# Retention kernel: projections of a slice and of the samples move from PSUM banks 0 and 1 to banks 2 and 3

## The chip, the cores and the metric

The kernel is one program that runs on all 8 cores of one Trainium2 chip (two dies of four cores). Each core takes one of the 8 prompts (2048 tokens) and 16 of the 128 sample sequences (4 tokens each, 64 tokens in all). The cores do not exchange data. The metric is the device time of one execution in microseconds, which is that of the slowest core.

## What is computed

The reference is one step of a two-layer decoder. Layer 0 mixes tokens by retention, layer 1 by sliding-window attention, and a SwiGLU block follows each. The change lies in the retention layer alone. Cut to what matters, with 4 heads, keys of 256, values of 512 and chunks of 128 tokens:

```
proj = rms_norm(x) @ w_in          # q, k (256 per head), v, g (512 per head)
q, k = rope(q), rope(k) / 16
# per head and chunk of 128 tokens, S is the head's 256 x 512 state
scores = (q @ k.T) * decay
o      = scores @ v + q_dec @ S
S_new  = gamma**C * S + k_dec.T @ v
y      = (silu(g) * rms_norm(o)) @ w_out
x      = x + y
```

The sample sequences go through the same mixer with one chunk of 4 tokens each and a state of their own, which is read from memory, updated and written back (128 states of 256 x 512 floats for a head over the whole chip, 16 a head and core).

## The kernel before

All five engines run streams that are written out by hand; each wait is a semaphore wait in front of an instruction. There is no scheduler: the order on an engine is that of the calls.

**The retention stage** is a loop over k = 0 to 63, head h = k // 16 and chunk c = k % 16, on the matrix engine in `pe_ret` (the same loop stands in `act_ret`, `pool_ret`, `dve_ret`). A group g = k // 4 is four chunks, for which q and k are projected together, as a *slice* of 512 tokens: `pe_slice`, L467, 8 matmuls for each of two halves. `slices(k)` places the k slice of the next group at k % 4 == 1 and its q slice at k % 4 == 2 (and both of group 1 at k == 3), while there is a next group: 29 values of k have one.

In one k the matrix engine does, in this order: the chunk's scores (L573, bank 4), the g projection of the next chunk (L490, bank 5 or 6), the v projection of the next chunk (L490, bank 4), the *state product* of one sample (`pe_state`, L589 and L593, banks 0 and 1; it stands between g and v where no slice came just before), some transposes (L499, L507), the chunk's own state product (L680, banks 2 and 3, "kv"), the output product (L690, L694), the out-projection of an earlier chunk (`pe_y`, L522, banks 0 and 1), then the slice if there is one, then at k = 2, 19, 35, 51 the samples' q and k (`pe_sqk`, L467 with 64 columns) and at k = 4, 20, 36, 52 the samples' v and g (`pe_svg`, L546).

**What frees a bank** is kept in `self.freed`, and `claim` waits for it before the first matmul that writes there. Banks 0 and 1 after the out-projection are freed by `dve_x` (L1000, the residual addition, one instruction per bank), after the sample's state product by `dve_s0` (L963). Banks 2 and 3 after kv are freed by `dve_sf` (L991; L988 for the first chunk of a head). A slice's banks are freed by the rotary products `dve_rope` (L943 and L944), and those of `pe_svg` by the four operations of `act_svs` (L751 to L755 on ScalarE).

**VectorE's order** in one k is: the second half of the previous k's slice (L943, L944), the masked scores `dve_stm` (L951, which frees bank 4 for the v projection), `dve_s0`, `dve_sf`, in head 3 a norm's transposed copy (L447), the sample's pads (L977, L978), `dve_x` twice, `dve_gated` (L1011), and the first half of this k's slice. At k = 20, 36, 52 there is `dve_osum` (L1016) ahead of the pads, and at the start of the next k `dve_gs` (L1021) ahead of `dve_stm` and `dve_sstm` (L956); from k = 5, 21, 37, 53 bank 4 is freed for v by `dve_sstm`.

Of the kernel before, what the change touches and what calls it, by code (L numbers as in the profile page):

```python
# [89 lines left out]
SQK = {(2, 19, 35, 51)[h]: h for h in range(RH)}  # L90
# [6 lines left out]
def slices(k):  # L97

    g, cc = k // 4, k % 4
    if k == 3:  # L100
        return [("k", 1), ("q", 1)]
    if k > 3 and g < 15 and cc in (1, 2):
        return [("kq"[cc - 1], g + 1)]
    return []

def outs(k):

    if k < 4:
        return []
    return [2 * (k - 4), 2 * (k - 4) + 1] if k < 7 else [k - 1]  # L110
# [79 lines left out]
class Mega:  # L190
# [433 lines left out]
    def pe_ret(self, q):  # L624
        q.wait_ge("cid", 16)
        for t in range(4):
            self.pe_nt(q, 0, t, 4 + t)
        self.pe_slice(q, "q", 0, (0, 1))
        self.pe_slice(q, "k", 0, (2, 3))
        self.pe_tokens(q, "v", 0, 4)  # L630
        self.claim(q, 6)
        self.pe_ktr(q, 0, 6)
        self.pe_tokens(q, "g", 0, 5)
        for k in range(NK):
            h, c = divmod(k, NT)
            g, cc = k // 4, k % 4
            bg, bt = (6, 5) if k % 2 == 0 else (5, 6)
            qb = self.qr[g % 2]
            c0 = cc * 128
            m = SAMPLES.get(k)  # L640

            late = bool(slices(k - 1)) or k in SFIRST
            if k != 4:
                self.pe_ret_scores(q, k)
            if k + 1 < NK:
                self.pe_tokens(q, "g", k + 1, bg)
            if m is not None and not late:
                self.pe_state(q, m, 0)
            if k + 1 < NK:
                self.pe_tokens(q, "v", k + 1, 4)  # L650
            if m is not None and late:
                self.pe_state(q, m, 0)
            if k == 4:
                self.pe_ret_scores(q, k)

            self.claim(q, bt)

            if k == 4:
                self.pe_ktr(q, k, bt, 6)
            if k + 1 < NK and k != 3:  # L660
                self.pe_ktr(q, k + 1, bt)
            if k in SKT:
                self.pe_sktr(q, SKT[k], bt)
            if k - 2 in SLAST:
                self.pe_sotr(q, SLAST.index(k - 2), bt)
            if k:
                self.pe_otr(q, k - 1, bt)

            if k - 2 in SLAST:
                self.freed[bt] = ("act_sotg", SLAST.index(k - 2) + 1)  # L670
            elif k in SKT:
                self.freed[bt] = ("act_sktok", 3 * SKT[k] + 3)
            elif k + 1 < NK and k != 3:
                self.freed[bt] = ("act_ktok", k + 2)

            q.wait_ge("act_ktok", k + 1)
            q.wait_ge("act_vc", k + 1)
            self.claim(q, 2, 2)
            for hf in range(2):
                ins = q.e.matmul(self.ps(2 + hf), lhsT=self.ktok[k % 2][:, hf * 128:(hf + 1) * 128], rhs=self.vc[k % 2], start=True, stop=True)  # L680
            ins.then_inc(self.S["pe_kv"], 1)
            self.freed[2] = self.freed[3] = ("dve_sf", k + 1)
            if h == RH - 1 and c >= 3:
                self.pe_nt(q, 1, c - 3, 4)
            if 7 <= k <= 9:
                self.pe_nt(q, 0, k + 5, 4)

            q.wait_ge("dve_stm", k + 1)
            self.claim(q, bg)
            ins = q.e.matmul(self.ps(bg), lhsT=self.sTm[k % 2], rhs=self.vc[k % 2], start=True, stop=c == 0)  # L690
            if c:
                q.wait_ge("act_sb", 15 * h + c)
                for hf in range(2):
                    ins = q.e.matmul(self.ps(bg), lhsT=qb[:, hf, c0:c0 + 128], rhs=self.Sb[:, hf, :], start=False, stop=hf == 1)  # L694
            ins.then_inc(self.S["pe_o"], 1)
            self.bank["o", k] = bg
            self.freed[bg] = ("dve_gated", k + 1)
            for kk in outs(k):
                self.pe_y(q, kk, 0)

            if k <= 5:
                for i, t in enumerate(NORMS.get(k, ())):
                    self.pe_nt(q, 0, t, (7 if k < 5 else 4, 0)[i])
            if k == 9:
                self.pe_nt(q, 0, 15, 4)
            for i, (what, gg) in enumerate(slices(k)):
                self.pe_slice(q, what, gg, ((0, 1), (7, 4))[i])
            if k in SQK:
                self.pe_sqk(q, SQK[k], 0, 1)
            if k + 1 in SFIRST:  # L710
                hh = SFIRST.index(k + 1)
                self.pe_svg(q, hh, 0 if hh else 7)
            if k - 3 in SLAST:
                self.pe_sy(q, SLAST.index(k - 3), 0)

# [1331 lines left out]
```

## Time and profile before

| | |
|---|---|
| median of 3 runs | 2034.21 us (2030.99 to 2180.35) |
| the profiled execution: device time | 2032.88 us |
| its span, on the slowest core (core 6) | 2031.3 us |
| spans of the eight cores | 2012.5 to 2031.3 us |
| granted clock of TensorE, mean of a core | 0.978 to 0.983 of full speed |
| retention stage | about 22 to 760 us of the span |
| feed-forward blocks and attention | about 760 to 2031 us |

The profile is of one execution. A row of a timeline gives the start, the duration, the engine and line, and in brackets how long the engine had been idle before it and what it waited for. A matmul's duration includes a tail that overlaps the next matmul: eight matmuls of 512 columns take 1.89 us from first start to last end, each lasts 0.38 us, and so one follows the other after about 0.216 us.

### The profile page before, as it was taken

To read this page: it belongs to the slowest core of one execution; us is meant where nothing else is said; L and a number is where in the kernel's file an instruction comes from. 1 tells how busy PE (TensorE), PEld (TensorE's weight loads), DVE (VectorE), ACT (ScalarE), POOL (GpSimd) and SP (SyncE) were. 2 spreads that over 40 slices of the span, in tenths; PEclk is the share of its full clock that TensorE was granted. 3 is DMA by queue.
4 is the path that set the end of the run, shared out by engine and by line. 5 is a ranking of instruction groups with operands and counts; after the bars stand their busy time and mean duration, and the time that the engine had idled before them with its cause. 6 is when DMAs were issued, how large, how long until landed. Compare 5 with 4: busy or idle time off the path is not lost.

```text
span 2031.3 us, 31185 instructions; the slowest of 8 cores (2012.5 to 2031.3 us)
## 1 busy us (share of the span) xinstructions
PE 1886.2 (93%) x10850; PEld 869.7 (43%) x10850; DVE 1028.1 (51%) x1528; ACT 732.8 (36%) x1201; POOL 346.0 (17%) x543
## 2 busy tenths in 40 slices
PE   5799999999989979999999996899988999999998
PEld 2344344444444434444444443444443444444444
DVE  2466566666656754333334456566652434333444
ACT  3554454554456641111111144566655111111110
POOL 3332222222222310000000013232330000000000
PEclk9899999999999999999999998999998999999999
DMA  8545744655562671533204202100033330330104
GB/s 162 145 99 114 159 114 117 154 136 124 128 146 89 149 176 21 81 77 63 41 7 68 42 1 40 24 1 1 1 48 45 63 63 2 62 55 8 32 11 161
DMA packets 103832, 153.89 MB, mean 76 GB/s; under 512 B 6464, under 2 KB 56640, under 8 KB 103616
## 3 DMA queue, kind: packets, MB, share of 16 engines
q0 software_dynamic: 59920, 59.91, 20.6%
q1 hardware_dynamic: 42672, 89.87, 14.0%
q8 instruction: 92, 1.51, 0.3%
q10 hardware_dynamic: 1088, 2.10, 0.3%
q14 instruction: 60, 0.49, 0.1%
HBM read 167.08 MB, written 48.76 MB: 106 GB/s over the span
## 4 chain that ended last, share of the span: by engine, by line
PE 79%; DVE 7%; issue 6%; ACT 3%; DMA 3%; POOL 1%; DVEq 0%; ACTq 0%; SPq 0%; POOLq 0%
PE PS L1157 30%; PE PS L1200 15%; PE PS L490 10%; PE PS L467 6%; PE PS L1460 3%; PE PS L1393 3%; PE PS L522 3%; DMA R<-w_ret_out 1%; PE PS L1381 1%; DVE R L447 1%; DVE R L1644 1%; DVE R L963 1%; DVE R L1000 1%; PE PS L589 1%; PE PS L1422 1%
## 5 line engine op out<-in xcount | busy, mean ns | idle before, releaser
L1157 PE MATMUL PS<-R 128*128 128x512 bf16 (+1 forms) x3520 | 666.1, 344 | 0.5 <-DVE R L1688 0.5
L1157 PEld LDWEIGHTS PS<-R 128*128 128x128 bf16 x3520 | 302.6, 98 | 348.0 <-issue 13.9
L1165 ACT ACTIVATE R<-PS 128x512 bf16<-128x512 f32 (+1 forms) x220 | 114.8, 522 | 761.2 <-PE PS L1157 761.1
L1200 PE MATMUL PS<-R 128*128 128x512 bf16 x1408 | 339.3, 384 | 9.9 <-DVE R L447 8.7
L1180 DVE TENSOR_TENSOR R<-R,PS 128x512 bf16<-128x512 bf16 (+1 forms) x220 | 130.5, 593 | 423.7 <-PE PS L1157 386.8
L1213 DVE TENSOR_TENSOR R<-R,PS 128x1024 f32<-128x1024 f32 x192 | 234.5, 1221 | 156.5 <-PE PS L1200 155.6
L490 PE MATMUL PS<-R 128*128 128x512 bf16 x1024 | 243.0, 384 | 2.1 <-DVE R L951 1.1
L1200 PEld LDWEIGHTS PS<-R 128*128 128x128 bf16 x1408 | 135.0, 99 | 169.3 <-issue 21.3
L467 PE MATMUL PS<-R 128*128 128x512 bf16 (+1 forms) x640 | 129.4, 359 | 18.9 <-DVE R L447 9.7
L490 PEld LDWEIGHTS PS<-R 128*128 128x128 bf16 x1024 | 94.1, 99 | 115.4 <-issue 25.0
L963 DVE SCALAR_TENSOR_TENSOR R<-R,PS 128x1024 f32<-128x1024 f32 x64 | 78.2, 1221 | 122.3 <-PE PS L593 122.2
L522 PE MATMUL PS<-R 128*128 128x512 bf16 x512 | 122.3, 382 | 9.8 <-DMA R<-w_ret_out 4.4
L725 ACT ACTIVATE R<-PS 128x512 bf16<-128x512 f32 x64 | 38.1, 595 | 177.3 <-PE PS L490 176.9
L393 POOL DMA_DIRECT2D R<-w_ffn_in x24 | 21.8, 912 | 465.8 <-PE PS L1157 462.7
L991 DVE SCALAR_TENSOR_TENSOR R<-R,PS 128x1024 f32<-128x1024 f32 x60 | 72.9, 1215 | 48.1 <-PE PS L680 48.1
L467 PEld LDWEIGHTS PS<-R 128*128 128x128 bf16 x640 | 54.7, 102 | 93.7 <-issue 45.4
L447 DVE TENSOR_TENSOR R<-PS,R 128x1024 bf16<-128x1024 bf16 (+1 forms) x68 | 80.1, 1187 | 28.6 <-PE PS L437 14.6
L1000 DVE TENSOR_TENSOR R<-R,PS 128x512 f32<-128x512 f32 x128 | 85.4, 680 | 12.4 <-PE PS L522 11.6
L427 ACT ACTIVATE R<-R 128x1024 bf16<-128x1024 f32 (+1 forms) x68 | 77.6, 1147 | 26.8 <-POOL R L421 26.6
L437 PE MATMUL PS<-R 128*128 128x128 bf16 (+1 forms) x544 | 43.9, 229 | 41.7 <-ACT R L427 35.8
L522 PEld LDWEIGHTS PS<-R 128*128 128x128 bf16 x512 | 47.1, 98 | 81.2 <-issue 32.4
L1547 ACT ACTIVATE R<-PS 128x1024 bf16<-128x1024 f32 x62 | 62.0, 1024 | 48.0 <-PE PS L1422 47.8
(162 smaller groups left out, 1993.9 us busy)
## 6 DMA issues: line engine op xcount, KB each, us to landing
R<-state SPq DMA_DIRECT2D x64, 512.0 KB, 5.4
ss_out<-R SPq DMA_DIRECT2D x64, 512.0 KB, 3.7
R<-w_ffn_in POOLq DMA_DIRECT2D x16, 1024.0 KB, 12.9
R<-xp SPq DMA_DIRECT2D x16, 512.0 KB, 7.3
R<-w_ret_in POOLq DMA_DIRECT2D x8, 1024.0 KB, 13.7
R<-w_ffn_out POOLq DMA_DIRECT2D x8, 1024.0 KB, 9.7
yp<-R SPq DMA_DIRECT2D x16, 512.0 KB, 2.7
R<-w_ffn_in POOLq DMA_DIRECT2D x8, 768.0 KB, 9.9
```

The source lines that it names most:

```text
L427: q.e.activation(out=self.hb[j % 2][0:n, :], in_=self.X[0:n, t, :], func=AF.Copy, scale=self.nst[0:n, j % 2, 1:2]).then_inc(self.S["act_nc ...
L447: q.e.tensor_tensor(out=self.HT[:, :, t * 128:t * 128 + n], in0=self.psb(self.bank["nt", j])[:, :, 0:n], in1=self.gainT[:, gi, :].unsqueez ...
L467: ins = q.e.matmul(dst, lhsT=w[:, dc, oc * 128:(oc + 1) * 128], rhs=self.HT[:, dc, tok0:tok0 + n], start=dc == 0, stop=dc == 7)
L490: ins = q.e.matmul(self.ps(b), lhsT=self.HT[:, dc, c * 128:(c + 1) * 128], rhs=self.W[name][:, dc, :], start=dc == 0, stop=dc == 7)
L522: ins = q.e.matmul(self.ps(b + hf), lhsT=self.out_in(k)[:, ec, :], rhs=self.W[name][:, ec, hf * 512:(hf + 1) * 512], start=ec == 0, stop=e ...
L963: q.e.scalar_tensor_tensor(out=v, in0=v, scalar=g4[m // NB], in1=self.ps2(b), op0=ALU.mult, op1=ALU.add).then_inc(self.S["dve_s0"], 1)
L1000: q.e.tensor_tensor(out=xv, in0=xv, in1=self.ps(b + hf), op=ALU.add).then_inc(self.S["dve_x"], 1)
L1157: ins = q.e.matmul(self.ps(bb)[:, 0:n], lhsT=w[:, dc, u * 128:(u + 1) * 128], rhs=self.HT[:, dc, tok0:tok0 + n], start=dc == 0, stop=dc == 7)
L1165: q.e.activation(out=self.sgl[i % 2][:, 0:n], in_=self.ps(self.bank["unit", i])[:, 0:n], func=AF.Silu).then_inc(self.S["act_fs"], 1)
L1180: q.e.tensor_tensor(out=self.aT[k % 2][:, u, 0:n], in0=self.sgl[i % 2][:, 0:n], in1=self.ps(self.bank["unit", i] + 1)[:, 0:n], op=ALU.mult ...
L1200: ins = q.e.matmul(self.ps(b + hf), lhsT=a[:, u, tt * 128:(tt + 1) * 128], rhs=w[:, u, hf * 512:(hf + 1) * 512], start=u == 0, stop=u == G ...
L1213: q.e.tensor_tensor(out=xv, in0=xv, in1=self.ps2(b), op=ALU.add).then_inc(self.S["dve_fx"], 1)
```

## The change

Three calls in `pe_ret` get other banks. The first slice of a k goes to banks 2 and 3 in place of 0 and 1, and so do the samples' q and k. The samples' v and g of heads 1 to 3 go to bank 2 in place of 0. Banks 2 and 3 are those of kv, the chunk's own state product.

```diff
             for i, (what, gg) in enumerate(slices(k)):
-                self.pe_slice(q, what, gg, ((0, 1), (7, 4))[i])
+                self.pe_slice(q, what, gg, ((2, 3), (7, 4))[i])
             if k in SQK:
-                self.pe_sqk(q, SQK[k], 0, 1)
+                self.pe_sqk(q, SQK[k], 2, 3)
             if k + 1 in SFIRST:
                 hh = SFIRST.index(k + 1)
-                self.pe_svg(q, hh, 0 if hh else 7)
+                self.pe_svg(q, hh, 2 if hh else 7)
```

No instruction is added, removed or moved; VectorE, ScalarE, GpSimd and the DMA queue of SP have the same instructions with the same waits. What differs is the waits in front of matmuls. On the matrix engine, around the k slice of one group (the k with k % 4 == 1), from the out-projection (L522) to the next k's kv (L680), before:

```order
329 L522 MATMUL PS<-R 128x512 [waits act_otg,dve_s0]
330 L522 MATMUL PS<-R 128x512 x7
331 L467 MATMUL PS<-R 128x512 [waits w6,dve_x]
332 L467 MATMUL PS<-R 128x512 x7
333 L467 MATMUL PS<-R 128x512 [waits dve_x]
334 L467 MATMUL PS<-R 128x512 x7
...
343 L593 MATMUL PS<-R 128x512 [waits dve_rope]
344 L593 MATMUL PS<-R 128x512
...
348 L680 MATMUL PS<-R 128x512 [waits dve_sf]
```

and the same place of the change:

```order
319 L522 MATMUL PS<-R 128x512 [waits act_otg,dve_s0]
320 L522 MATMUL PS<-R 128x512 x7
321 L467 MATMUL PS<-R 128x512 [waits w6,dve_sf]
322 L467 MATMUL PS<-R 128x512 x15
...
331 L593 MATMUL PS<-R 128x512 [waits dve_x]
332 L593 MATMUL PS<-R 128x512
...
336 L680 MATMUL PS<-R 128x512 [waits dve_rope]
```

The slice no longer waits for the two residual additions (`dve_x`) but for `dve_sf`; the sample's state product waits for `dve_x` in place of `dve_rope`, and kv for `dve_rope` in place of `dve_sf`.

## Rows read from the trace of the kernel before

**Rows 1.** The page: its span, and the busy time of each engine.
```profile
span 2031.3 us, 31185 instructions; the slowest of 8 cores (2012.5 to 2031.3 us)
PE 1886.2 (93%) x10850; PEld 869.7 (43%) x10850; DVE 1028.1 (51%) x1528; ACT 732.8 (36%) x1201; POOL 346.0 (17%) x543
```

**Rows 2.** Busy time by stretch: PE, PEld, DVE, ACT, POOL, granted clock, DMA share, GB/s.
```profile
93.00:720.00 627.00, 589.48 (x3256) 259.08 (x3255) 403.35 (x711) 334.36 (x568) 170.02 (x253) 0.99 0.52 126
```

**Rows 3.** Waits of the matrix engine from 93 to 720 us: total, times, longest.
```profile
PE PS L467 <- DVE R L1000: 8.3, 19, 1.1
PE PS L589 <- ACT R L720: 5.3, 3, 3.4
PE PS L546 <- DVE R L1000: 5.0, 3, 1.8
PE PS L467 <- DVE R L447: 5.0, 2, 2.7
```

**Rows 4.** The slices' group in the list of lines, same stretch: busy, idle before.
```profile
L467 PE MATMUL PS<-R 128*128 128x512 bf16 (+1 forms) x544 | 108.4, 353 | 14.2 <-DVE R L1000 8.3 <-DVE R L447 5.0
```

**Rows 5.** Timeline of PE and DVE around a k slice (k % 4 == 1).
```profile
300.75 1.89 PE L522 MATMUL PS<-R 128*128 128x512 bf16 x8
302.72 3.61 PE L467 MATMUL PS<-R 128*128 128x512 bf16 x16
306.17 0.28 PE L573 MATMUL PS<-R 128*128 128x128 bf16 x2
310.90 0.59 PE L680 MATMUL PS<-R 128*128 128x512 bf16 x2
...
300.36 1.22 DVE L991 SCALAR_TENSOR_TENSOR R<-R,PS 128x1024 f32<-128x1024 f32 x1
301.90 0.67 DVE L1000 TENSOR_TENSOR R<-R,PS 128x512 f32<-128x512 f32 x1
307.05 0.68 DVE L944 SCALAR_TENSOR_TENSOR R<-PS,R 128x512 f32<-128x512 f32 x1
307.65 0.28 DVE L951 TENSOR_TENSOR R<-PS,R 128x128 bf16<-128x128 f32 x1
```

**Rows 6.** The same around a q slice (k % 4 == 2).
```profile
255.72 1.89 PE L522 MATMUL PS<-R 128*128 128x512 bf16 x8
257.86 3.61 PE L467 MATMUL PS<-R 128*128 128x512 bf16 x16 [0.25 <-DVE R L1000]
...
257.04 1.36 DVE L1000 TENSOR_TENSOR R<-R,PS 128x512 f32<-128x512 f32 x2
```

**Rows 7.** The same around a slice of head 3.
```profile
620.69 1.89 PE L522 MATMUL PS<-R 128*128 128x512 bf16 x8
623.71 3.61 PE L467 MATMUL PS<-R 128*128 128x512 bf16 x16 [1.13 <-DVE R L1000]
...
624.08 0.74 DVE L1011 SCALAR_TENSOR_TENSOR R<-PS,R 128x512 bf16<-128x512 f32 x1
```

**Rows 8.** Timeline of PE, DVE and ACT around the samples' v and g, k = 20.
```profile
276.76 1.89 PE L522 MATMUL PS<-R 128*128 128x512 bf16 x8
280.43 1.92 PE L546 MATMUL PS<-R 128*64 128x512 bf16 x16 [1.79 <-DVE R L1000]
282.44 3.62 PE L490 MATMUL PS<-R 128*128 128x512 bf16 x16
287.32 0.59 PE L680 MATMUL PS<-R 128*128 128x512 bf16 x2
...
284.29 0.59 ACT L755 ACTIVATE R<-PS 64x512 bf16<-64x512 f32 x1
...
282.98 0.21 DVE L956 TENSOR_TENSOR R<-PS,R 64x64 bf16<-64x64 f32 x1
```

**Rows 9.** PE in the timeline, the g and v projections after k = 52.
```profile
614.09 3.80 PE L490 MATMUL PS<-R 128*128 128x512 bf16 x16
```

**Rows 10.** Busy time by stretch: the slice after a stall of 2.3 us, k = 5.
```profile
116.90:122.00 5.10, 5.10 (x17) 1.99 (x18) 1.80 (x3) 0.00 (x0) 0.00 (x0) 0.68 0.95 103
```

## The prediction, made before the changed kernel was run

> **What bounds the kernel now.** I first read the page. The matrix engine is busy 93% of the span and no other engine over 51% [rows 1], so the time is matrix work plus the holes in it, and a change of waits can at most take holes away. Next the busy time by stretch: from 93 to 720 us, where the loop of retention is in its steady form, PE is busy 589.5 of 627 us at a granted clock of 0.99 [rows 2]. Some 37 us are holes there. Then the waits in that stretch: the largest is L467, the slices and the samples' q and k, behind L1000, the residual addition: 8.3 us in 19 waits; L546, the samples' v and g, waits 5.0 us in 3 for the same line [rows 3]. The change takes both away. The slices' 5.0 us behind L447 are a wait for normed tokens that they read, not for a bank, and stay. So do the 5.3 us for sample states (L720) [rows 3].
>
> **The slices.** How long is one hole? Here two readings differ. The idle column gives 0.25 us at a q slice [rows 6]. But a matmul lasts 0.38 us in the trace and the next follows after 0.216 (eight: 7 x 0.216 + 0.38 = 1.89), so 0.16 us of each stall lie under the tail of the last matmul. From start to start: the out-projection begins at 255.72 and eight matmuls take 8 x 0.216 = 1.72, so the slice could begin at 257.44; it begins at 257.86, **0.42 us late** [rows 6]. At a k slice: 300.75 + 1.72 = 302.47 against 302.72, **0.24 us late**, though the trace names no wait [rows 5]. That it is one is seen on VectorE: L1000 for bank 0 ends at 301.90 + 0.67 = 302.57 and the slice begins 0.15 later; at the q slice the first L1000 ends near 257.04 + 0.67 = 257.71, again 0.15 before the slice. In head 3, L447 stands ahead of L1000: 620.69 + 1.72 = 622.41 against 623.71, **1.29 us late** [rows 7].
>
> The places: 29 values of k have a slice and four the samples' q and k. At k = 3 and 5 and 9 the slice needs tokens whose norm is later than the bank, and k = 2 is the same case: nothing gained. That leaves 29. All holes in front of L467 in this stretch come to 14.2 us by the idle column, 5.0 of it behind L447 [rows 4]; so 9.2 are left, and with the hidden 0.16 for each of 29 that is 9.2 + 4.6 = **13.8 us**.
>
> The Trainium skill, page "Perfetto Trace Analysis", section "Identifying the Most-Contended Engine", holds that matmul busy time is no good measure of the distance to the limit, because matmuls are pipelined. By busy time and idle column these places would be worth 9.2 us, by start to start 13.8; the rows agree with the rule, since the 0.24 us at the k slice have no idle entry at all.
>
> Is anything left of the hole? The slice now waits for L991. It starts at 300.36 and lasts 1.22, done at 301.58, while the slice may start at 302.47 [rows 5]: 0.9 us of cover. A wait that is met costs nothing: L573 waits for a semaphore too and starts at 306.17, exactly 16 x 0.216 after the slice's 302.72 [rows 5]. I take zero; the bound from above is that hole of 0.24 at each of 29 places if it were no wait, 7.0 us, against which the 0.15 us on VectorE speaks.
>
> **What waits instead.** kv (L680) of the next k waits for the slice's second rotary product. That ends at 307.05 + 0.68 = 307.73, kv starts at 310.90: 3.2 us of cover [rows 5]. It moves with the slice, so the cover stays. The sample's state product waits for L1000 of the previous k, which stands on VectorE ahead of L944 (307.05), while the product comes after g and v. Free. The tight place is another: the v projection of the next chunk needs bank 4, freed by L951 behind that second rotary product. The slice starts at 302.72; v starts after it, two scores and eight g matmuls, 302.72 + 3.45 + 0.11 + 1.73 = 308.01; L951 ends at 307.93 [rows 5]. Only 0.08 us of cover. Does VectorE keep up when the slice comes earlier? It starts the slice's second half when the slice ends, and must then be through with L1011 and the first half. In head 3, the worst: L1011 ends near 624.08 + 0.67 = 624.75, the first half takes 2 x 0.6, so 625.95; the slice, now from 622.41, ends at 622.41 + 3.45 + 0.16 = 626.02 [rows 7]. It keeps up by 0.1 us; elsewhere L1000 and L1011 come 0.9 us earlier against the slice. So the 13.8 stand; if head 3 lost 0.1 us at its five places it would be 0.5 us.
>
> **The samples' v and g.** At k = 20 the out-projection ends its issue at 276.76 + 1.72 = 278.48, L546 starts at 280.43: 1.95 us of hole [rows 8]. It goes: bank 2 is freed by L991. But what comes next is fixed elsewhere. The second v projection needs L956, which ends at 282.98 + 0.21 = 283.19, behind a chain over ScalarE, GpSimd and VectorE that does not depend on L546. Before, v starts at 282.44 + 1.72 = 284.16. Now it could start at 282.21 and must wait until about 283.3. So **0.87 us** are gained, at k = 20 and at 36 alike. At k = 52 v already waits for L956: 16 matmuls take 3.80 in place of 3.61 [rows 8, 9]. There nothing is gained. Sum: 2 x 0.87 = **1.7 us**. Bounds: 0 and the whole holes, 5.0 + 3 x 0.16 = 5.5 us. The last of the four operations of ScalarE that now free bank 2 for kv ends at 284.29 + 0.59 = 284.88, no later than before, and kv, now from 287.32 - 0.87 = 286.45, has 1.6 us of cover [rows 8].
>
> **Sum.** 13.8 + 1.7 = 15.5 us. The profile's own execution took 2032.9 us, 1.6 more than its span; so 2017.4 for it, and 2018.7 against the median of the runs, which is 1.3 higher. I say **2018**. Nothing after 760 us changes, and the loads of weights and states are issued at the same k, so they move along; of the places where the loop waits for w_ret_out and for states, none has a slice between the issue of the load and its use but for the states, where at most one (0.4 us) at three waits is lost.
>
> **The rivals.**
> 1. *Absorbed.* The loop has other chains in it (VectorE's L951 with 0.08 us of cover, states that arrive late: 5.3 us in 3 waits [rows 3]). If the earlier slice runs into L951 and loses the 0.24 at each of 29 places, 7.0 of the 15.5 us go: 8.5 gained, 2025. If nothing at all is gained, 2034. For it: the thin cover. Against: the cover is set by the end of the slice, and moves with it. 17 in 100, at about 2026.
> 2. *More than forecast.* The samples' v and g give the whole 5.5 us: 13.8 + 5.5 = 19.3, 2015. The granted clock could add something: after the 2.3 us stall at k = 5 the sixteen matmuls ran at 0.68 [rows 10], 5.2 us in place of 3.6. The stalls that go away are all under 2 us and no low stretch follows them (the slice after 1.13 us takes 3.61 [rows 7]). 10 in 100, at 2013 to 2015.
> 3. *Slower: VectorE falls behind at bank 4.* The slice no longer waits for VectorE, and so nothing holds the matrix engine back to it. If VectorE comes one L1011 (0.67 us) later to the second rotary product than I reckon, L951 is late by 0.6 beyond its cover at 29 places: 17 us lost against 15.5 gained, 2036. It decides from a lateness of about 0.6 us. Against: in head 3 alone is the reckoned slack as small as 0.1; elsewhere it is about 0.4 or more [rows 5, 7]. 4 in 100 that it ends above 2034.
> 4. *The change does nothing*, because the order of PSUM banks isn't what holds the slice. The 0.15 us from the end of L1000 to the slice's start at two kinds of places speaks against it. Under 2 in 100, 2034.
>
> **How the numbers follow.** The forecast has 67 in 100. Its own range: the bounds of the v and g (2014.9 to 2020.4), and about 2 us either way for the runs (2031.0 and 2034.2 are the lowest and the median of before), 2013 to 2023. To reach 8 in 10 I take in rival 1's partial loss and most of rival 2: 2011 to 2028. A measurement of this kernel can tell some 2% from no change, 41 us; no case reaches that. Faster by over 2% 0.01, within 2% 0.97, slower by over 2% 0.02 (what I can't see, most of it clocks).
>
> **What the changed profile would show.** Right: no wait of L467 or L546 behind L1000; L467 exactly 1.72 us after L522 at k and q slices and in head 3; L680 without waits; L490 at k = 21 and 37 with about 1 us behind L956; the loop's stretch shorter by 15 us and the rest as long. Wrong: L490 behind L951 at many k (rivals 1 and 3), L467 still 0.24 late after L522 (then the k slice's hole was no wait and 7 us fall out), or a granted clock that falls below 0.98.

## The result, and the profile after

| | before | after |
|---|---|---|
| median of 5 runs each | 2034.59 us | 2016.17 us |
| ratio, 95% interval | | 0.9911 (0.9897 to 0.9925) |
| profiled execution, span of the slowest core | 2031.3 us (core 6) | 2015.0 us (core 1) |
| spans of the eight cores | 2012.5 to 2031.3 us | 2001.0 to 2015.0 us |

The ratio is a gain of 18.1 us (15.3 to 21.0) on 2034.59. Forecast were 2018, a gain of 16, within 2011 to 2028. The interval reaches from just under the 15.5 us that the prediction adds up to well above them, so the time alone does not say whether the sum was right; the traces have to. In some executions, whatever the kernel, the cores of one die or of both run at a lower clock and the time is longer; ratios leave these out and medians don't, so the experiments below are compared by ratio.

The page after, against [rows 1]:

```profile
span 2015.0 us, 31185 instructions; the slowest of 8 cores (2001.0 to 2015.0 us)
PE 1876.0 (93%) x10850; PEld 868.6 (43%) x10850; DVE 1027.9 (51%) x1528; ACT 734.3 (36%) x1201; POOL 345.3 (17%) x543
```

The work of VectorE, ScalarE and GpSimd is the same within 1.5 us. The waits of the matrix engine from 93 to 720 us, against [rows 3] (total, times, longest):

```profile
PE PS L522 <- DMA R<-w_ret_out: 8.3, 3, 4.0
PE PS L467 <- DVE R L447: 5.1, 2, 2.7
PE PS L589 <- ACT R L720: 4.3, 4, 1.7
PE PS L490 <- DVE R L956: 3.2, 3, 1.5
...
PE PS L614 <- DVE R L1000: 1.6, 3, 1.1
...
PE PS L680 <- ACT R L739: 1.2, 1, 1.2
...
PE PS L490 <- DVE R L951: 0.2, 1, 0.2
```

L467 and L546 no longer wait for L1000. L467's idle time in this stretch falls from 14.2 us [rows 4] to 5.1, all of it behind L447, as forecast. Three waits of L490 behind L956 are new, as forecast, and one small one behind L951. L680 (kv), which now waits for the rotary products, never does so in the list: its cover held. Its one wait is for L739 (the chunk's keys, copied by ScalarE), and the kernel before had it too (1.3 us).

The timeline around a k slice, a q slice and a slice of head 3, against [rows 5 to 7]:

```profile
294.65 1.89 PE L522 MATMUL PS<-R 128*128 128x512 bf16 x8
296.37 3.62 PE L467 MATMUL PS<-R 128*128 128x512 bf16 x16
299.82 0.28 PE L573 MATMUL PS<-R 128*128 128x128 bf16 x2
...
251.89 1.89 PE L522 MATMUL PS<-R 128*128 128x512 bf16 x8
253.61 3.62 PE L467 MATMUL PS<-R 128*128 128x512 bf16 x16
...
607.72 1.89 PE L522 MATMUL PS<-R 128*128 128x512 bf16 x8
609.45 3.62 PE L467 MATMUL PS<-R 128*128 128x512 bf16 x16
```

In all three the slice starts 1.72 to 1.73 us after the out-projection, the bare issue time of eight matmuls. The holes of 0.24, 0.42 and 1.29 us are gone. The 0.24 us in front of the k slices, which the trace had never listed as a wait, was one.

VectorE at that slice of head 3, the place with the least slack:

```profile
611.12 0.73 DVE L1011 SCALAR_TENSOR_TENSOR R<-PS,R 128x512 bf16<-128x512 f32 x1
611.78 0.67 DVE L943 SCALAR_TENSOR_TENSOR R<-PS,R 128x512 f32<-128x512 f32 x1
612.38 0.67 DVE L944 SCALAR_TENSOR_TENSOR R<-PS,R 128x512 f32<-128x512 f32 x1
613.17 0.69 DVE L943 SCALAR_TENSOR_TENSOR R<-PS,R 128x512 f32<-128x512 f32 x1
```

The first half ends its issue at 612.38 + 0.60 = 612.98 and the second starts at 613.17: it waits for the slice, not for VectorE. VectorE is ahead by about 0.2 us (0.1 was reckoned).

The g and v projections behind a slice, before (k slice of [rows 5]) and after (the q slice above):

```profile
306.28 3.68 PE L490 MATMUL PS<-R 128*128 128x512 bf16 x16
```

```profile
257.18 3.68 PE L490 MATMUL PS<-R 128*128 128x512 bf16 x16
```

Sixteen such matmuls that nothing holds take 3.62 us [rows 8]. So v was about 0.07 us late already before the change, and is as late after it. The reason fits the rows: L951 ends at 307.93, and 0.15 us for the hand-over to the matrix engine, as read behind L1000, make 308.08, where v could start at 308.01. The prediction's cover of 0.08 us left the hand-over out; there is none. As the lateness is the same on both sides, it does not touch the gain.

At k = 20 and k = 52, against [rows 8, 9]:

```profile
273.70 1.92 PE L546 MATMUL PS<-R 128*64 128x512 bf16 x16
...
278.47 1.89 PE L490 MATMUL PS<-R 128*128 128x512 bf16 x8 [0.86 <-DVE R L956]
...
278.12 0.20 DVE L956 TENSOR_TENSOR R<-PS,R 64x64 bf16<-64x64 f32 x1
...
603.04 1.89 PE L490 MATMUL PS<-R 128*128 128x512 bf16 x8 [1.53 <-DVE R L956]
```

The hole in front of L546 is gone but for 0.1 us, and L490 now stands behind L956 for 0.86 us of idle, 1.01 from start to start (at 36 the same); at k = 52 it is 1.69, all that was gained there. From the start of the out-projection to L585, the first matmul behind v, it is 9.22 us before and 8.41 after at k = 20, 9.23 and 8.41 at 36, 9.08 and 9.09 at 52: 1.6 us gained in all.

### The profile page after: what moved, and what is told of

Its sections match the earlier page's. It is cut to its first block, busy times and chain, and to the rows that moved or that the text cites. A ratio compares the mean times of both kernels' runs of the same rounds, so it can differ in the third digit from the quotient of the medians.

```text
span 2015.0 us, 31185 instructions; the slowest of 8 cores (2001.0 to 2015.0 us)
## 1 busy us (share of the span) xinstructions
PE 1876.0 (93%) x10850; PEld 868.6 (43%) x10850; DVE 1027.9 (51%) x1528; ACT 734.3 (36%) x1201; POOL 345.3 (17%) x543
## 4 chain that ended last, share of the span: by engine, by line
PE 80%; DMA 5%; DVE 5%; issue 5%; ACT 4%; POOL 1%; DVEq 0%; ACTq 0%; POOLq 0%; SPq 0%
PE PS L1157 30%; PE PS L1200 15%; PE PS L490 9%; PE PS L467 5%; PE PS L522 4%; PE PS L1460 3%; PE PS L1393 3%; DMA R<-w_ret_out 2%; DMA R<-w_ret_in 2%; PE PS L1381 2%; DVE R L1644 1%; DVE R L447 1%; PE PS L1422 1%; PE PS L589 1%; DVE R L1688 1%
## 5 line engine op out<-in xcount | busy, mean ns | idle before, releaser
L1157 PE MATMUL PS<-R 128*128 128x512 bf16 (+1 forms) x3520 | 666.1, 344 | 0.5 <-DVE R L1688 0.5
L1157 PEld LDWEIGHTS PS<-R 128*128 128x128 bf16 x3520 | 302.8, 99 | 347.9 <-issue 14.1
L490 PE MATMUL PS<-R 128*128 128x512 bf16 x1024 | 240.3, 381 | 7.9 <-DVE R L956 3.2
L490 PEld LDWEIGHTS PS<-R 128*128 128x128 bf16 x1024 | 93.2, 98 | 120.2 <-issue 29.2
L522 PE MATMUL PS<-R 128*128 128x512 bf16 x512 | 124.2, 386 | 13.6 <-DMA R<-w_ret_out 8.3
L467 PE MATMUL PS<-R 128*128 128x512 bf16 (+1 forms) x640 | 126.6, 354 | 8.2 <-DVE R L447 8.2
L725 ACT ACTIVATE R<-PS 128x512 bf16<-128x512 f32 x64 | 38.2, 597 | 159.3 <-PE PS L490 158.8
L447 DVE TENSOR_TENSOR R<-PS,R 128x1024 bf16<-128x1024 bf16 (+1 forms) x68 | 80.1, 1187 | 28.5 <-DMA R<-c_rowmask 15.4
L1000 DVE TENSOR_TENSOR R<-R,PS 128x512 f32<-128x512 f32 x128 | 85.4, 680 | 18.0 <-PE PS L522 17.4
L467 PEld LDWEIGHTS PS<-R 128*128 128x128 bf16 x640 | 55.9, 101 | 74.7 <-issue 19.0
L522 PEld LDWEIGHTS PS<-R 128*128 128x128 bf16 x512 | 47.3, 98 | 86.4 <-issue 38.7
L437 PE MATMUL PS<-R 128*128 128x128 bf16 (+1 forms) x544 | 43.5, 228 | 42.1 <-ACT R L427 36.2
## 6 DMA issues: line engine op xcount, KB each, us to landing
R<-w_ffn_in POOLq DMA_DIRECT2D x16, 1024.0 KB, 13.8
```

Of the source, the lines that this page charges most:

```text
L447: q.e.tensor_tensor(out=self.HT[:, :, t * 128:t * 128 + n], in0=self.psb(self.bank["nt", j])[:, :, 0:n], in1=self.gainT[:, gi, :].unsqueez ...
L467: ins = q.e.matmul(dst, lhsT=w[:, dc, oc * 128:(oc + 1) * 128], rhs=self.HT[:, dc, tok0:tok0 + n], start=dc == 0, stop=dc == 7)
L490: ins = q.e.matmul(self.ps(b), lhsT=self.HT[:, dc, c * 128:(c + 1) * 128], rhs=self.W[name][:, dc, :], start=dc == 0, stop=dc == 7)
L522: ins = q.e.matmul(self.ps(b + hf), lhsT=self.out_in(k)[:, ec, :], rhs=self.W[name][:, ec, hf * 512:(hf + 1) * 512], start=ec == 0, stop=e ...
L1000: q.e.tensor_tensor(out=xv, in0=xv, in1=self.ps(b + hf), op=ALU.add).then_inc(self.S["dve_x"], 1)
L1157: ins = q.e.matmul(self.ps(bb)[:, 0:n], lhsT=w[:, dc, u * 128:(u + 1) * 128], rhs=self.HT[:, dc, tok0:tok0 + n], start=dc == 0, stop=dc == 7)
```

## Experiments

**Each part alone.** The slices alone in banks 2 and 3, and the samples' v and g alone in bank 2, both on the kernel before:

```diff
-                self.pe_slice(q, what, gg, ((0, 1), (7, 4))[i])
+                self.pe_slice(q, what, gg, ((2, 3), (7, 4))[i])
```

> The kernel before with the slices alone in banks 2 and 3; the samples' q and k and their v and g stay in bank 0 (and 1). Theory (each place pays its own hole behind the residual addition): the 26 holes in front of slices go (0.24 us at a k slice, 0.42 at a q slice, 0.8 to 1.3 in head 3), in sum 13.8 - 2.1 = 11.7 us; the three holes of the samples' q and k (0.40, 0.41, 1.29) and the three of their v and g (1.95, 1.95, 1.61) stay as they are: 2034.2 - 11.7 = 2022.5. Rival (the k slice's 0.24 is no wait but a cost of the place): 11 x 0.24 = 2.6 us stay and it is 2025; each k slice still starts 0.24 late. Rival (the chip takes it back elsewhere): new waits of the v projection behind the masked scores (L951), less than half gained, 2029 or more.

```diff
-                self.pe_svg(q, hh, 0 if hh else 7)
+                self.pe_svg(q, hh, 2 if hh else 7)
```

> The kernel before with the samples' v and g of heads 1 to 3 alone in bank 2. Theory: the three holes of 1.95, 1.95 and 1.61 us go, and a new wait of the second v projection behind L956 of 1.0, 1.0 and 1.7 us comes in their place, net gain 1.7 us: 2032.5, no difference that the times can tell. Rival (holes are simply paid out): 5.5 us gained, 2028.7, and no wait behind L956.

Measured: slices 0.9944 (0.9931 to 0.9958), 11.4 us of 2035.3 gained where 11.7 were expected; v and g 0.9990 (0.9980 to 0.9999), 2.0 us where 1.7 were. The waits from 93 to 720 us of the slices' kernel, then of the other's:

```profile
PE PS L546 <- DVE R L1000: 5.0, 3, 1.8
...
PE PS L467 <- DVE R L1000: 1.6, 3, 1.1
```

```profile
PE PS L467 <- DVE R L1000: 8.2, 18, 1.1
...
PE PS L490 <- DVE R L956: 3.2, 3, 1.5
```

In the first, of the holes behind L1000 that the change is about, only the three of the samples' q and k and the three of v and g are left, and every k slice starts without its 0.24. In the second 5.0 us of waits have become 3.2 behind L956. So both rivals of the slices' term (the 0.24 is no wait; the chip takes it back) fall by the trace; the time alone (8.5 to 14.0 us) would leave room for the first, which gives 9.1. The two parts and the 2.1 us of the three later samples' q and k make 15.5 us, and the whole change gave 18.1: a difference within the intervals, but one that the traces explain, as the part on the 3 us shows.

**How near VectorE is to the path.** One operation more on VectorE at each slice after k = 3, on the changed kernel: once ahead of the slice's first rotary half, once behind its second. Its result goes unused.

```diff
             if slices(k):
+                if k > 3:
+                    q.e.tensor_reduce(out=self.spare, in_=self.rcos[:, 0:512], axis=AX.X, op=ALU.add)
                 self.dve_rope(q, *slices(k)[-1], 0)
```

> The changed kernel with one more VectorE operation ahead of the first half of each slice's rotary products (a sum over 512 constants, estimated at 0.6 us from L951's and L943's rows; its result is not used). It asks how much slack VectorE has there. Theory: the op is swallowed by VectorE's idle time ahead of both halves (0.69 and 0.37 us before the change) outside head 3; in head 3, where the slack was reckoned at 0.1 us, L951 comes about 0.45 us late at four places. 2 us in all: 2018. Rival (VectorE is already on the path after the change): all of 0.6 at 27 places, 16 us, 2032.

```diff
                 self.dve_rope(q, *slices(k - 1)[-1], 1)
+                if k > 4:
+                    q.e.tensor_reduce(out=self.spare, in_=self.rcos[:, 0:512], axis=AX.X, op=ALU.add)
```

> The changed kernel with the same extra operation behind the second half of each slice's rotary products, ahead of the masked scores L951. It asks how thin the cover of the v projection is. Theory: cover is 0.08 us, so at each of 27 places the v projection waits for L951 about 0.5 us: 14 us more, 2030, with 27 waits of L490 behind L951. Rival (the cover is larger than reckoned, bank 4 is not the next limit): under 3 us more, 2019 or less.

The operation took 0.67 us, 0.60 with the next following. Ahead of the first half it cost nothing: 0.9905 (0.9886 to 0.9924), against 0.9911 without it. Behind the second it cost nearly the whole gain: 0.9988 (0.9978 to 0.9998), 15.7 us over the changed kernel's ratio. The waits of the two (lines above the insertion are one further down than in the kernel before, so L491 is the g and v projections and L952 the masked scores):

```profile
PE PS L491 <- DVE R L952: 1.0, 4, 0.3
```

```profile
PE PS L491 <- DVE R L952: 14.0, 29, 0.5
```

and around a k slice of the second:

```profile
308.87 1.89 PE L491 MATMUL PS<-R 128*128 128x512 bf16 x8
311.25 1.89 PE L491 MATMUL PS<-R 128*128 128x512 bf16 x8 [0.49 <-DVE R L952]
```

From start to start 2.38 us in place of 1.73: 0.65 late, and as 0.07 of that was there without the extra operation, 0.58 were lost, where 0.60 were put in and 0.52 expected. The operation stands at 28 slices (27 were counted): 28 x 0.58 = 16.2 us, within the intervals of the 15.7. So there is no cover behind the second half, and ahead of the first half the same operation vanishes in the engine's idle time, but for four waits of at most 0.3 us. That is why an earlier slice did not hurt: the chain to the v projection begins at the *end* of the slice.

**Where the v and g lost their gain.** L1021 moved behind L951 and L956, on the changed kernel:

```diff
-            if k - 1 in SLAST:
-                self.dve_gs(q, SLAST.index(k - 1))
...
             if k in SFIRST:
                 self.dve_sstm(q, SFIRST.index(k))
+            if k - 1 in SLAST:
+                self.dve_gs(q, SLAST.index(k - 1))
```

> The changed kernel with VectorE's L1021 (the samples' gate of the head before) moved behind the masked scores L951 and L956 at k = 21, 37 and 53. Theory: the waits of the second v projection behind L956 (1.01, 1.02 and 1.69 us from start to start after the change) exist because L951 and L956 stand behind L1021, which waits for a chain over ScalarE and GpSimd. Moved ahead of it they are done before v could start, the three waits vanish, 3.7 us: 2012.5. That shows that the 3.8 of 5.5 us not gained at the samples' v and g sit there. Rival (L956 is late for another reason, the rotary products or the scores): the waits stay at 0.5 us or more, nothing gained, 2016.

0.9886 (0.9864 to 0.9907), median 2010.4. VectorE at k = 21:

```profile
275.63 0.27 DVE L951 TENSOR_TENSOR R<-PS,R 128x128 bf16<-128x128 f32 x1
275.83 0.21 DVE L956 TENSOR_TENSOR R<-PS,R 64x64 bf16<-64x64 f32 x1
276.28 0.75 DVE L1021 SCALAR_TENSOR_TENSOR R<-R 64x512 bf16<-64x512 f32 x1 [0.25 <-POOL R L858]
```

No wait of L490 behind L956 is left on the matrix engine, at any of the three places. So the gain went where the forecast put it. The time's change against the changed kernel (0.9911 to 0.9886, 5 us, intervals that overlap) agrees with the 3.7 expected but does not prove it, also because the two ratios come from two chips.

**The same hole at the samples' out-projection.**

```diff
-                self.pe_sy(q, SLAST.index(k - 3), 0)
+                self.pe_sy(q, SLAST.index(k - 3), 2)
```

> The changed kernel with the samples' out-projection (L614, at k = 23, 39, 55) in bank 2 in place of 0. Theory: it is the same hole as that of the slices, 0.41, 0.41 and 1.28 us behind L1000, and goes, 2.1 us: 2014, which the times cannot tell but the trace can: no wait of L614 in the loop behind L1000. Rival (kv of the next k then waits for L1005, which now frees bank 2): L680 waits at k = 24, 40, 56 and nothing is gained.

The three waits of L614 behind L1000 are gone from the list, none of L680 came, and one of L490 behind L951 of 0.43 us did, in head 3. 0.9892 (0.9871 to 0.9912); by the trace 2.1 - 0.6 = 1.5 us, which the times cannot tell.

**The load of w_ret_out.** Its wait had grown from 4.4 us (two waits of at most 2.3) in the profile before to 8.3 (three, at most 4.0).

```diff
-    LOADS = {5: ("rq1",), 6: ("rk1",), 8: ("rv1",), 12: ("rg1",), 15: ("ro1",), 17: ("rq2",), 19: ("rk2",), 24: ("rv2",), 27: ("rg2",),
-             31: ("ro2",), 32: ("rq3",), 33: ("rk3",), 40: ("rv3",), 43: ("rg3",), 47: ("ro3",), 48: ("fg0_0",), 56: ("fu0_0",), 59: ("fo0_0",)}
+    LOADS = {5: ("rq1",), 6: ("rk1",), 8: ("rv1",), 12: ("rg1",), 14: ("ro1",), 17: ("rq2",), 19: ("rk2",), 24: ("rv2",), 27: ("rg2",),
+             30: ("ro2",), 32: ("rq3",), 33: ("rk3",), 40: ("rv3",), 43: ("rg3",), 46: ("ro3",), 48: ("fg0_0",), 56: ("fu0_0",), 59: ("fo0_0",)}
```

> The changed kernel with the loads of w_ret_out for heads 1 to 3 issued at k = 14, 30 and 46 in place of 15, 31 and 47, a k (some 8 us) earlier. Theory: the waits of L522 for w_ret_out (up to 4.2 us each, 6.7 us a core on the mean of the changed kernel's profile, 5.1 in that of before) are a load that is issued about 13 us ahead of its use and takes 15; they vanish, and 4 to 7 us are gained: 2010 to 2012. Rival (the load is slow because the DMA engines are full, and only takes from the states' loads): the waits of L589 for L720 grow by as much, nothing gained.

0.9858 (0.9840 to 0.9877), median 2003.99: 10.8 us by ratio against the changed kernel (about 6 to 16 by the intervals, and on another chip), where 4 to 7 were expected. The wait is gone on all cores, and the cores lie closer together (1996.3 to 2001.3 us, where the changed kernel had 2001.0 to 2015.0). On the mean of the cores the two profiles' spans are 2009.0 and 1998.5 us, 10.5 apart, where the waits for this load were 6.7. So it is not only the slowest core that gains more than its waits. Part of the rest is clock. Behind the longest of these waits the out-projection itself was slow, on the changed kernel:

```profile
237.84 3.57 PE L522 MATMUL PS<-R 128*128 128x512 bf16 x8 [4.01 <-DMA R<-w_ret_out]
```

That is 3.57 us in place of 1.89, at a granted clock of 0.50.

Then both kernels with this load early and the changed one again, on one chip:

> The kernel before with the loads of w_ret_out for heads 1 to 3 issued a k earlier (k = 14, 30, 46). It and the next kernel differ by the change alone, both without the wait for w_ret_out, whose size varies from core to core (0.6 to 7.2 us) and blurs the comparison. Theory: the loads' wait (5.1 us on the mean of the cores, and the low clock behind it) goes: 2034.9 - 6 = 2029, or as far down as 2024 (the same edit of the changed kernel gave 12 us). Rival (the earlier slices are what makes the load late, so it costs the kernel before nothing): 2034.

> The changed kernel with the same earlier loads, beside e9_before_ro on one chip. Theory: the change is worth its 15.5 us where no load waits blur it; this kernel is 15.5 us under e9_before_ro (13.8 of the slices and samples' q and k, 1.7 of the samples' v and g). Rival (part of the 18 us seen was the loads' luck or an interplay with them): under 12 or over 19 us between the two.

> The changed kernel as it is, again, beside the two others. It says how far a profile's waits for loads vary from one execution to the next without any edit: w_ret_out was 6.7 us on the mean of the cores in its first profile, 5.1 in that of before. Theory (these waits are chance, not the change): 3 to 7 us here too, and the time 2016 to 2019. Rival (the change makes the loads wait more): 6.5 us or more again.

Ratios 0.9977 (0.9945 to 1.0009), 0.9899 (0.9843 to 0.9954) and 0.9893 (0.9835 to 0.9950): the executions scattered on this chip, and the intervals are too wide to tell 12 from 19 us. They don't confirm the 10.8 us of the early load either: on this chip the changed kernel's ratio is 0.9899 with it and 0.9893 without, and that of the kernel before 0.9977 with it. How much the early load is worth stays open. On the change itself the four cores that had a granted clock of 0.98 in both profiles say more, before with the early load and then the change with it:

```profile
core 4: 2017.1 us, clock 0.982
core 5: 2017.7 us, clock 0.984
core 6: 2021.6 us, clock 0.981
core 7: 2022.2 us, clock 0.981
```

```profile
core 4: 1998.9 us, clock 0.982
core 5: 2002.7 us, clock 0.981
core 6: 2004.4 us, clock 0.981
core 7: 2006.1 us, clock 0.981
```

Means of 2019.7 and 2003.0: 16.6 us. Over all executions of the two, the cores with a granted clock above 0.976 have mean spans of 2017.8 (56 of them) and 1999.5 (24): 18.3 us. So the gain is there without any wait for w_ret_out. And in the repeat of the changed kernel that wait was 2.9 us on the mean of the cores, where its first profile had 6.7 and that of before 5.1: its growth was chance, as far as these profiles tell, and not the change.

**The 3 us too many.** The first L546 (k = 4) comes at 102.1 us on the mean of the cores before, and at 99.8 after; it is in a stretch that I had called untouched. The matrix engine at k = 2 and 3, on core 6 before and core 1 after (L437 are the transposes of tile 6, L467 the samples' q and k of head 0, then both slices of k = 3; the last line of each is the busy time by stretch, with the granted clock, from L467 to L680):

```profile
62.80 0.61 PE L437 MATMUL PS<-R 128*128 128x128 bf16 x8 [0.32 <-ACT R L427]
65.09 1.49 PE L467 MATMUL PS<-R 128*128 128x64 bf16 x32 [1.68 <-DVE R L447]
...
77.17 9.75 PE L467 MATMUL PS<-R 128*128 128x512 bf16 x32 [1.59 <-DVE R L447]
...
65.09:71.79 6.70, 6.70 (x57) 3.67 (x58) 1.94 (x10) 1.02 (x4) 2.42 (x7) 0.75 1.03 293
```

```profile
64.72 0.61 PE L437 MATMUL PS<-R 128*128 128x128 bf16 x8 [0.33 <-ACT R L427]
65.17 1.10 PE L467 MATMUL PS<-R 128*128 128x64 bf16 x32
...
76.69 8.61 PE L467 MATMUL PS<-R 128*128 128x512 bf16 x32 [1.58 <-DVE R L447]
...
65.17:71.20 6.03, 5.22 (x60) 2.82 (x57) 3.60 (x12) 2.87 (x5) 3.92 (x10) 1.00 1.01 321
```

The transposes of tile 6 go to bank 0 and are read by L447. The samples' q and k came right behind them into the same bank, and waited 1.68 us. In bank 2 they don't. From the last transposes to the slices it is 14.37 us before and 11.97 after, 2.4 less; and the slices' own 32 matmuls take 9.75 and 8.61 us, at 0.216 us each they would take 7.1, so part of them runs at the lower of the two clock levels (1.2 in place of 2.4 GHz) in both.

The hole is not the whole of it. From start to start it shrinks from 2.29 us to 0.45, by 1.84. The rest is clock: before, the matrix engine had sat idle 1.42, 0.32 and 1.68 us between 60.4 and 65.1 us, and the samples' q and k and the projections behind them then ran at a granted clock of 0.75; after, without the 1.68, at 1.00. So it is on all cores of these two profiles (0.71 to 0.79 before, 1.00 after, from the samples' q and k to L554). The mean of the cores from the transposes to the first L546 is 38.2 us before and 35.1 after; take 1.84 for the hole, and about 1.0 that a new wait of v behind L951 gives back (0.81 of idle and the tail), and some 2.2 us are left for the clock. That split is an estimate. Undone alone, on the changed kernel:

```diff
-                self.pe_sqk(q, SQK[k], 2, 3)
+                self.pe_sqk(q, SQK[k], *((0, 1) if k == 2 else (2, 3)))
```

> The changed kernel with one bank undone: the samples' q and k of head 0 (k = 2) back in banks 0 and 1; those of the other heads and all slices stay in 2 and 3. The prediction said that this place gains nothing, because it took the wait behind L447 there for one on its tokens. But every profile with the change has one wait of L467 behind L447 less before 100 us (1.7 us), and its loop starts about 2 us earlier. New theory: the wait was on bank 0, written just before by the transposes of tile 6; undone, a wait of L467 behind L447 of 1.68 us is back at about 65 us of the span, and the first L546 comes 2 to 3 us later than in the changed kernel (99.9 and 100.5 us on the mean of the cores in its two profiles, 102.1 in that of before): 2 to 3 us longer. Rival (the 2 us at the start are the loads' luck or a stretch of low clock): the wait may be back but the first L546 stays at 100 to 100.5 us.

```profile
66.11 0.61 PE L437 MATMUL PS<-R 128*128 128x128 bf16 x8 [0.32 <-ACT R L427]
68.39 1.86 PE L467 MATMUL PS<-R 128*128 128x64 bf16 x32 [1.68 <-DVE R L447]
```

The wait is back, and with it the low clock (0.74 from the samples' q and k to L680); the first L546 comes at 103.5 us on the mean of the cores. The ratio is 0.9926 (0.9907 to 0.9945), 3 us worse than the 0.9911, within the intervals. The stretch is steadier than the times: from the start of kv at k = 1 to the first L546 it is, on the mean of eight cores, 49.4 us before, 49.1 with the slices alone, 49.4 with v and g alone and 50.0 in this kernel, but 46.4 in the changed one (47.4 in its repeat on another chip). **3.1 us** belong to that one place, by the first pair of profiles; by the others it is 2 to 3.6.

By stretch, on the mean of the eight cores, the profiles before and after are 2024.2 and 2009.0 us long, 15.2 apart: 2.3 up to the first L546, 13.8 from there to the first matmul behind retention (L1157), and 0.8 longer in the rest. In the middle stretch the waits for loads of w_ret_out and of states had grown from 7.3 to 9.2 us, which is put down to chance, as it was 6.3 in the repeat of the changed kernel; 13.8 + 1.9 = 15.7 us are what the holes there gave, and 15.0 are the sum of the parts below.

**A version that beats both.** The changed kernel with L1021 behind L956, the samples' out-projection in bank 2 and w_ret_out a k earlier:

> The changed kernel with the three edits together: L1021 behind L956, the samples' out-projection in bank 2, w_ret_out a k earlier. Theory: the holes are each paid out on their own, 3.7 + 2.1 + 5 = 11 us: 2005. Rival (they hide each other, or DMA is the limit): 2010 or more.

0.9840 (0.9822 to 0.9859), median 1999.6 us: 14.4 us under the changed kernel by ratio, 32.5 under that of before. Its waits from 93 to 720 us:

```profile
PE PS L589 <- ACT R L720: 7.0, 5, 2.2
PE PS L467 <- DVE R L447: 5.1, 2, 2.7
PE PS L522 <- DVE R L963: 2.5, 3, 1.7
```

What is left are states and normed tokens that come late, and the state product's bank that the out-projection waits for.

## Why the prediction was right, and where not

1. *The holes are waits for bank 0, 0.24, 0.42 and 1.29 us from start to start, 13.8 us at 29 places*: right at each kind of place. Less 0.37 us behind k = 51, where one L490 now stands behind L951 (0.2 of idle and the tail), it is 13.4 us. The reading from start to start was the right one: the slices alone gave 11.4 us, their share of 13.8 less 2.1; by the idle column it would have been about 7.6 (9.2 less the 1.6 that stayed), outside the interval. The Trainium skill ("Perfetto Trace Analysis", "Identifying the Most-Contended Engine") says that matmul busy time misleads, because matmuls are pipelined. The trace agrees: the 0.24 us at the k slices have no idle entry.
2. *A wait that is met costs nothing; kv and the sample's state product are covered*: right.
3. *The cover of the v projection is 0.08 us and moves with the slice*: that it moves with the slice is right, shown from both sides by the extra operation. Its size is not: v was and is 0.07 us late, as L951's end was taken without the 0.15 us of hand-over that the prediction had read elsewhere. Had the cover not moved along, this step would have been too favourable.
4. *v and g give 0.87 at k = 20 and 36 and nothing at 52, because L956 takes over*: right: 0.81 and 0.82 us by the rows, 1.6 in all, where 1.7 were reckoned; 2.0 (0.2 to 4.1) measured alone.
5. *The samples' q and k at k = 2 are the same case as k = 3, 5 and 9: nothing gained.* **Wrong.** At k = 3, 5 and 9 the slice reads the tokens of the norm that it waits for. The samples' q and k read tile 16, normed at k = 0; what they waited for was the bank, lent to tile 6's transposes just before. The step took the name of the releaser (L447) for the reason. It was worth 3.1 us: 1.84 for the hole, the rest for the clock behind it, less what the new wait behind L951 took.
6. *Loads move along*: right within chance; in later profiles the wait for w_ret_out was as short as 2.9 us on the mean of the cores.

The sum by these: 13.4 + 1.6 + 3.1 = 18.1 us, against 18.1 (15.3 to 21.0) measured and 15.5 reckoned. That the two agree to a tenth is luck, given the interval. The forecast time was good because its two large terms were; that the missed term was small and lay on the gain's side was luck too. Rival 2 had the sign of the miss and one of its two mechanisms: the v and g gave no more than forecast, but the granted clock did add. Its ground against the clock, that the stalls which go are under 2 us and no low stretch follows them, holds at the places it counted; at k = 2, which it did not count as a stall that goes, a low stretch followed 1.68 us.

## What to carry to other kernels

Where two pieces of work follow each other on the matrix engine into the same PSUM bank, the second waits for the full way around: last matmul, a reading operation of 0.67 us and about 0.15 us back. A bank whose reader is already through costs nothing, and exchanging banks is free if the next user of each bank still has its cover. Measure such holes from start to start, as the tail of the last matmul (0.16 us) hides part or all of them from the idle column, and for each wait behind another engine ask whether it is for data or for a bank: the same releaser, L447, stood for both here. Where several holes follow each other closely, look at the granted clock behind them: here the matmuls behind the last one ran at 0.75, and at 1.00 without it. Then look at what waits next: where a chain through other engines ends just behind the hole, the gain stops there.

## What was unexpected

The 0.24 us in front of every k slice had no entry among the waits and was wholly real. The waits for the 1 MB loads of w_ret_out (three of them, up to three waits a core) came to between 0.6 and 7.2 us on the cores of one execution, and to 2.9 and 6.7 us on their mean in two executions of one kernel. Issuing the loads one k earlier was worth 10.8 us on one chip, more than half of what the change itself gave, and nothing that the times could tell on another.
